# A weight stream with another row stride, loads of four pieces, and a ring of sixteen

**Profile.** The page is one execution under the profiler, slowest core; times in us unless marked ns, Lnnn a source line. Parts: engine busy times, 40 slices in busy tenths (PEclk is TensorE's granted clock), DMA queues, the critical chain, the costliest instruction groups (busy, mean ns, idle before and its releaser), DMA issues.

```text
span 543.7 us, 4137 instructions; the slowest of 8 cores (540.4 to 543.7 us)
## 1 busy us (share of the span) xinstructions
PE 406.5 (75%) x1824; PEld 148.3 (27%) x1824; DVE 35.9 (7%) x115; ACT 32.2 (6%) x81; POOL 23.8 (4%) x42
## 2 busy tenths in 40 slices
PE   0999989985858686766867586677759668685785
PEld 0343434522212241321322222222213123131231
DVE  0201133204000000000000000000000000000003
ACT  0000122300010000000000000000000000000010
POOL 3850000000000000000000000000000000000000
PEclk9999999998898898879978978898799789888899
DMA  8999999999999999999999999999999999999994
GB/s 234 338 336 331 331 330 331 332 338 336 340 340 332 333 336 340 345 327 338 342 338 342 338 339 335 338 341 338 344 330 338 338 321 350 324 336 329 327 324 163
DMA packets 11545, 178.66 MB, mean 329 GB/s; under 512 B 1284, under 2 KB 1540, under 8 KB 2824
## 3 DMA queue, kind: packets, MB, share of 16 engines
q1 hardware_dynamic: 11232, 177.27, 96.9%
q10 hardware_dynamic: 296, 1.13, 0.8%
HBM read 177.87 MB, written 0.52 MB: 328 GB/s over the span
## 4 chain that ended last, share of the span: by engine, by line
DMA 98%; DVE 1%; issue 0%; PE 0%; SPq 0%; DVEq 0%
DMA raw<-in_w_rows 98%; PE ps L624 0%; DVE y_row L558 0%; DVE y_row L545 0%; DVEq L142 0%; SPq L287 0%; SPq L277 0%; DVE stats L490 0%; DVE meanvar L493 0%; SPq L289 0%; DVE stats L479 0%; DVE rstd L499 0%
## 5 line engine op out<-in xcount | busy, mean ns | idle before, releaser
L602 PE MATMUL ps<-raw,x1t 128*64 128x512 f32 x704 | 202.0, 727 | 94.2 <-DMA raw<-in_w_rows 93.5
L602 PEld LDWEIGHTS ps<-raw,x1t 128*64 128x64 f32 x704 | 56.5, 162 | 225.4 <-DMA raw<-in_w_rows 118.3
L612 PE MATMUL ps<-raw,hm 128*64 128x384 f32 (+2 forms) x480 | 77.8, 468 | 14.2 <-DMA raw<-in_w_rows 14.2
L612 PEld LDWEIGHTS ps<-raw,hm 128*64 128x64 f32 x480 | 34.0, 144 | 68.0 <-issue 52.2
L612 PE MATMUL ps<-raw,o_cols 128*64 128x512 f32 x128 | 30.0, 599 | 4.1 <-DMA raw<-in_w_rows 4.1
L523 DVE TENSOR_TENSOR hm<-sg,ps 128x256 f32<-128x256 f32 x11 | 4.6, 422 | 381.2 <-ACT sg L385 381.2
L602 PE MATMUL ps<-raw,head 128*64 128x512 f32 x128 | 29.4, 598 | 0.0
L378 ACT ACTIVATE gu_rows<-ps 128x512 f32<-128x512 f32 x11 | 6.6, 597 | 357.1 <-PE ps L602 357.1
L318 POOL TENSOR_SCALAR bias<-head 64x192 f32<-64x192 f32 x32 | 21.9, 684 | 10.2 <-DMA head<-in_head 7.6
L587 PE MATMUL ps<-raw 128*128 128x512 f32 x32 | 17.3, 689 | 0.0
L721 PE MATMUL ps<-y_row,pick 4*128 4x512 f32 x8 | 7.2, 1069 | 12.7 <-DMA y_row<-in_ln 12.7
(11 more groups left out here) (77 smaller groups left out, 108.1 us busy)
## 6 DMA issues: line engine op xcount, KB each, us to landing
raw<-in_w_rows SPq DMA_DIRECT2D x34, 3072.0 KB, 18.7
raw<-in_w_rows SPq DMA_DIRECT2D x29, 2048.0 KB, 12.5
raw<-in_w_rows SPq DMA_DIRECT2D x4, 1024.0 KB, 10.4
raw<-in_w_rows SPq DMA_DIRECT2D x4, 512.0 KB, 11.5
raw<-in_w_rows SPq DMA_DIRECT2D x2, 768.0 KB, 11.7
raw<-in_x_halo ACTq DMA_DIRECT2D x1, 1024.0 KB, 11.0
head<-in_head SPq DMA_DIRECT2D x1, 632.0 KB, 9.6
raw<-in_w_rows SPq DMA_DIRECT2D x2, 256.0 KB, 11.0
```

What stands on the lines that cost most here:

```text
L602: step = nc.tensor.matmul(ps[half(h), bank, :], lhs(piece.part, b), slot[:, columns(2 * b + h)], start=first, stop=last)
L612: step = nc.tensor.matmul(ps[half(h), bank, 0:width], lhs, slot[:, cols], start=first, stop=last)
```

**Starting point.**

- median of 3 runs: 542.53 us (542.1 to 544.15)
- span of the profiled execution, slowest core: 543.7 us (cores 540.4 to 543.7)
- PE busy: 406.5 us, 75%
- DVE, ACT, POOL busy: 35.9, 32.2, 23.8 us
- DMA moved: 178.66 MB, mean 329 GB/s
- queue of the weights: 177.27 MB, 96.9% of 16 engines' span

**Reference program.**

```python
def reference(x, a_w_in, a_sinks, a_w_out, ..., ln_g, ln_b, ffn_w_gate_up, ffn_w_down):
    y = swa_sink_attention(x, a_w_in[0], a_sinks[0], a_w_out[0])   # 32 heads of 64, 4 KV heads
    x = layer_norm(ALPHA * x + y, ln_g[0, 0], ln_b[0, 0])
    g, u = jnp.split(x @ ffn_w_gate_up[0], 2, axis=-1)             # width 2 * 5632
    return layer_norm(ALPHA * x + (silu(g) * u) @ ffn_w_down[0], ln_g[0, 1], ln_b[0, 1])
```

**Patch.** The padding at the end of each row of the weights grows from 1,024 to 8,192 columns. A row's content is 344,064 columns, so the rows lie 1,409,024 bytes apart, 43 times 32 KB, where they lay 1,380,352 bytes apart, 337 times 4 KB. The loads of the middle hold four pieces (32 KB of each row), and as the middle starts at piece 36, each of their row runs starts at a multiple of 32 KB in the row. The middle ends two pieces earlier. The ring has 16 places, and the halo of x gets a buffer of its own, so the wait for the kv pieces goes.

```diff
-ROW_GAP = 1024
+ROW_GAP = 8192
...
-WIDE = 3
+WIDE = 4
...
-    bound_again = near_end - 22
+    bound_again = near_end - 24
...
-    RAW = 18
+    RAW = 16
...
+        x_halo_cols = sb("x_halo_cols", [P, KD, HALO])
...
-        assert KD * HALO == PIECE_COLS
         ring = raw[:, :, :].rearrange("p s c -> p (s c)")
-        xh = raw[:, RAW - 1, :].rearrange("p (k t) -> p k t", t=HALO)
+        xh = x_halo_cols
...
                 last = load.first + load.count - 1
-                if last == RAW - 1:
-
-                    sp.wait_ge(w_used, KV_END + 1)
                 if last >= RAW:
                     sp.wait_ge(w_used, last - RAW + 1)
...
-            act.dma_start(xh, x_halo).then_inc(xh_in, 16)
+            act.dma_start(xh[:, :, :], x_halo).then_inc(xh_in, 16)
```

**Forecast.** The prediction took the stream of weights to bound the kernel from end to end. From 542.5 us it took 1.5 us for larger loads and 1.5 us for aligned runs: 539.5 us, 8 times in 10 between 532 and 549.

**Effect.** About level: a run takes 0.39% more time than it did.

The changed kernel takes 545.17 us (median of 19 executions, 541.88 to 548.36) beside 542.78 us for the kernel before (19 executions, 541.67 to 544.18). The ratio is 1.0039, 95% interval [1.0027, 1.0052]: slower by about 0.4%, where 0.6% faster was forecast.

What follows compares the result with a forecast made beforehand.

Steps and rivals of the forecast that it cites:

- the weight stream: Whole kernel: the stream of weights bounds it from end to end; the queue waits 449.3 us for landings, 1.1 us for TensorE.
- a ring of sixteen: Loads of weights: sixteen places in the ring should cost nothing, since TensorE keeps up in the middle.
- 32 KB placement of the rows: Weight rows in memory: aligned runs give a small further gain, about 1.5 us; called the larger unknown.
- The rival named in the prediction: Weight stream: rate falls 2% (338 to 331 GB/s), about 552 us; slower by over 0.5% had chance 0.25.
- The gain from larger loads: Middle of the kernel: loads of four instead of three save 0.015 us a piece, 1.5 us over 100 pieces.

**Why the prediction was wrong.**

**What bounds the kernel.** The prediction said that the weight stream sets the time and that a ring of sixteen costs nothing. Both held. The queue that loads the weights waited 453.0 us for landings and 0.6 us for TensorE, and the new loads, ring and halo buffer together with the old distance between the rows (the stride) took 0.9991 [0.9978, 1.0005] and 0.9998 [0.9982, 1.0014] of the kernel before on two chips.

**The main cause of the outcome: the row stride.** The prediction gave the 32 KB placement of the rows a gain of 1.5 us. It is a loss. On one chip, with all else the same and loads of four pieces in both, rows 43 times 32 KB apart took 544.74 us in the mean, and rows 337 times 4 KB apart 543.08 us: 1.65 +- 0.93 us for the padding alone. With 48 times 32 KB the fastest execution took 595.7 us, 9.7% above the kernel before, at 293 to 318 GB/s in the middle where the old stride has about 340. On another chip 44 times 32 KB took 1.0030 and 43 times 1.0013 of the kernel before. The strides run slower in the order of the largest power of two in them: 4 KB, 32 KB (43 times), 128 KB (44 times), 512 KB (48 times). That is also the order of their paddings, 4 to 192 KB a row, and no run tells the two apart. This step failed in its sign, and it had no row behind it: no trace of the kernel before had a second stride. The rival named in the prediction (a stride of a multiple of 32 KB brings the runs of sixteen engines onto the same banks or channels of memory) came true in its direction, at 0.1 to 0.4% for 43 times and not the 2% priced; its mechanism is not shown.

The Trainium skill, "DMA: Bandwidth & Descriptors", section "Latency and other measured facts", tells a like thing of copies between HBM tensors in tiles of 128 rows whose pitch (the stride) is a large power of two (207 GB/s at 512 KB, 103 at 4 MB), says that 4 KB more on the pitch of 4 MB restored the full rate, and calls aliasing of memory channels an inference. The runs here agree in direction: a pitch of 3 times 512 KB costs 9.7% or more, and the one that is an odd multiple of 4 KB has the best time. That banks or channels are the reason is not shown by any run here either.

**The gain from larger loads.** The prediction read 0.03 us a piece between loads of two and of three, and took half of that again, 1.5 us, for loads of four. The direction may be right; the size was too large for what the time shows. The mean rate of the middle over eight cores was 338.8 GB/s with loads of three and 339.9 with loads of four in one profile each on one chip, about 1 us in 313, and in the time of the whole kernel it can't be told from nothing. The reading came from one core, the slowest, and set loads of two at the start and near the end against loads of three in the middle, stages that differ in more than the size of the load. In the same profile, over eight cores, the late loads of two take 3.05 to 3.17 us a piece and the loads of three 3.09 to 3.13, and the core that was read has the highest figure of both: that comparison carried no price per run.

**Where the loss shows.** In the spans of the cores, most of it is in their mean: on the chip where the padding alone was compared, the mean of the eight cores' spans was 540.8 us at 43 times 32 KB and 539.6 us at the old stride, 1.24 of the 1.65 us. The rest is that the cores lie further apart, and the slowest sets the time: it took 2.1 us more than the mean core at 43 times, 1.7 us at the old stride, and 1.5 us in the kernel before; in the 19 executions of the changed kernel it took 2.7 us more (543.2 and 540.5 us). In the changed kernel's profile the first pair of cores streams at 331 and 332 GB/s while the early loads of two run, and the second at 339 and 338. Which pair is slowest changes from one execution to the next. In which stage of the kernel the rate falls is not shown: the profiles are single executions and disagree on it.

**What stays open.** The kernel before with only its padding grown, and so with loads of three, took 1.0003 [0.9989, 1.0018] on one chip, and the changed kernel with its runs moved 4 KB off the 32 KB boundary 0.9996 [0.9980, 1.0011]. The changed kernel was not run beside these two, and its own three measurements are 1.0039, 1.0025 and 1.0013, so the intervals are too wide to set one against the other. Whether the loss at 43 times needs the loads of four, or the runs' start on the boundary, is not settled. That with loads of four the loss goes with the padding is; whether it is the power of two in the stride or the length of the padding is not. The loss at 43 times was compared with the old stride directly on one chip alone.

**What to carry to other kernels.**

For a kernel that streams rows of one wide array into 128 partitions, the distance between the rows is a parameter of the rate: of the four that ran here, the odd multiple of 4 KB was the best and the multiple of 512 KB by far the worst, so measure before rounding it up to a large block. A price read from two stages of one core mixes the stage with the change; compare the same stage over all cores. Here, where the landings of one queue make up nearly the whole chain at 338 GB/s, loads of 4 MB in place of 3 MB brought at most a few tenths of a per cent.

**What the runs showed of the hardware.**

The effect of the stride is far from linear: with loads of four, 43 and 44 times 32 KB cost 0.1 to 0.4%, 48 times costs 9.7% and more, with executions between 595.7 and 653.5 us. The two cores of a pair slow down together. With rows 48 times 32 KB apart the middle ran at 303 and 303, 318 and 318, 318 and 317, 293 and 293 GB/s in the four pairs, and the spans were 577.4 and 577.0 us in the first pair, 581.0 and 576.5 us in the third, 598.6 and 599.6 us in the last. The Trainium skill, "HBM Reference", section "Specifications (TRN2)", has the two cores of a domain share its bandwidth, about 358 GB/s for each; the two cores of a pair slow together here, which fits that, and the best middle rate of a core on any chip was 345 GB/s. Chips differ by more than the change does: the kernel before took 534.8 us on one and 543.1 to 543.2 us on two others.
